# Layer 0's first input chunks: load order, place of the token splits, order of the first products, and three more banks

## The edit

- Loads: the first weight chunk is issued once the first two thirds of the tokens have landed, the second once all have, and chunks 2 to 5 each once the chunk two before it has landed. The second part of the constants is issued ahead of chunk 4 instead of behind chunk 1; VectorE waits for it ahead of the first rotation instead of ahead of the layer. GpSimd issues the loads of the p rows and the router behind its squares instead of ahead of them.
- Splits: ScalarE splits four token tiles ahead of the first cast instead of one; VectorE splits a tile two copies behind its copy out of PSUM, ahead of its first cast; the vector and state copies come ahead of that cast, `more_squares` behind it.
- Products: for chunks 0 and 1 TensorE does the two products with high weights once the high part is there, slice by slice for both tiles in chunk 0, and the products with low weights once the low part is. The statistic comes between the two chunks.
- Banks: tiles 3, 4 and 5 of the layer go to banks 4, 5 and 6 instead of into the ring of three. The transposes of the p rows, which use banks 4 to 7, come behind chunk 4 instead of behind chunk 1. Chunks 2 to 13 of layer 0 are written out instead of looped.

```diff
@@ -306,7 +306,7 @@
         epsb = sb("epsb", [128, 1])
         sgate = sb("sgate", [128, 1])
         eps_done, pprod = sem("eps_done"), sem("pprod")
-        ms_ready = sem("ms_ready")
+        ms_ready, in_x0 = sem("ms_ready"), sem("in_x0")
 
         def x_at(norm, j):
 
@@ -316,6 +316,12 @@
                 return x_ready, 8 * (norm // 3 - 1) + j + 1
             base = {0: 1, 1: TB[0]["o"], 2: TB[0]["down1"], 4: TB[1]["o"]}[norm]
             return tile_taken, base + j + 1
+
+        IN_BANK = {TB[0]["in"] + 3: 4, TB[0]["in"] + 4: 5, TB[0]["in"] + 5: 6}
+
+        def in_bank(p):
+
+            return IN_BANK.get(p, p % RING)
 
         def turn_of(norm):
 
@@ -395,7 +401,7 @@
             sp.dma_start(con[:, 0:256], A["constants"][:, 0:256]).then_inc(in_id, 16)
             xp = A["x_prompt"].rearrange("b t f -> (b t) f")
             xs = A["x_sample"].rearrange("b t f -> (b t) f")
-            sp.dma_start(xtok[:, 0:2, :], xp[0:2 * TT, :].rearrange("(i p) f -> p i f", p=TT)).then_inc(in_x, 16)
+            sp.dma_start(xtok[:, 0:2, :], xp[0:2 * TT, :].rearrange("(i p) f -> p i f", p=TT)).then_inc(in_x0, 16)
             sp.dma_start(xtok[0:SEQ - 2 * TT, 2, :], xp[2 * TT:SEQ, :]).then_inc(in_x, 16)
             sp.dma_start(xtok[SEQ - 2 * TT:TT, 2, :], xs).then_inc(in_x, 16)
 
@@ -407,9 +413,13 @@
                 win = rows(A["w_in"][l], 8)
                 if l == 0:
                     for i in range(14):
+                        if i < 2:
+                            sp.wait_ge(*((in_x, 32) if i else (in_x0, 16)))
+                        elif i < RAW:
+                            sp.wait_ge(raw_landed[i - 2], 16)
+                        if i == 4:
+                            sp.dma_start(con[:, 256:], A["constants"][:, 256:]).then_inc(in_con, 16)
                         load(b["in"] + i, win[:, :, 256 * i:256 * i + 256])
-                        if i == 1:
-                            sp.dma_start(con[:, 256:], A["constants"][:, 256:]).then_inc(in_con, 16)
                 else:
                     for i in range(2):
                         load(b["in"] + i, win[:, :, 256 * i:256 * i + 256])
@@ -500,14 +510,14 @@
 
             pp = A["p_prompt"].rearrange("l b t f -> (b t) l f")
             ps_ = A["p_sample"].rearrange("l b t f -> (b t) l f")
+            pool.memset(ub[:, :, 0:2], 0.0).then_inc(pad_done, 1)
+            pool.wait_ge(pad_done, 1)
+            squares(0)
             for i in range(2):
                 pool.dma_start(ptok[:, i, :].rearrange("p (l f) -> p l f", l=2), pp[TT * i:TT * i + TT]).then_inc(in_p, 16)
             pool.dma_start(ptok[0:80, 2, :].rearrange("p (l f) -> p l f", l=2), pp[2 * TT:SEQ]).then_inc(in_p, 16)
             pool.dma_start(ptok[80:88, 2, :].rearrange("p (l f) -> p l f", l=2), ps_).then_inc(in_p, 16)
             pool.dma_start(wrr[:, :].rearrange("p (k n) -> p k n", n=NE), A["w_router"][0].rearrange("(k p) n -> p k n", p=128)).then_inc(in_wr, 16)
-            pool.memset(ub[:, :, 0:2], 0.0).then_inc(pad_done, 1)
-            pool.wait_ge(pad_done, 1)
-            squares(0)
             for l in range(DEPTH):
                 t = TB[l]
 
@@ -805,9 +815,9 @@
             nc.scalar.activation(idr[:, :], ident, ACT.Copy).then_inc(idr_done, 1)
             act.wait_ge(eps_done, 1)
             act.wait_ge(tile_taken, 1)
-            split_x(0, range(0, 1))
+            split_x(0, range(0, 4))
             cast(0)
-            split_x(0, range(1, 8))
+            split_x(0, range(4, 8))
             cast(1)
             for l in range(DEPTH):
                 b, t = CB[l], TB[l]
@@ -816,7 +826,7 @@
                 root(mixn)
                 for i in range(1, 14):
                     cast(b["in"] + i + AHEAD)
-                    if l == 0 and i == 2:
+                    if l == 0 and i == 5:
                         act.wait_ge(p_ready, 1)
                         nc.scalar.activation(ph[:, :, :], PS[:, 4:8, 0:T], ACT.Copy).then_inc(p_hi, 1)
                 act.wait_ge(a32, l + 1)
@@ -1271,26 +1281,31 @@
             def take(p, dst, in1, op=ALU.mult, turns12=0):
 
                 dve.wait_ge(tile_ready, p + 1 + turns12)
-                v.tensor_tensor(dst, PS[:, p % RING, 0:T], in1, op).then_inc(tile_taken, 1)
+                v.tensor_tensor(dst, PS[:, in_bank(p), 0:T], in1, op).then_inc(tile_taken, 1)
 
 
             v.memset(epsb[:, :], EPS).then_inc(eps_done, 1)
             dve.wait_ge(tile_ready, 1)
             v.tensor_copy(vec[:, 0:56], PS[:, 0, 0:56]).then_inc(tile_taken, 1)
+            def first_split(j):
+
+                dve.wait_ge(tile_taken, 2 + j)
+                split_x(0, 0, j)
+
             for j in range(KT):
                 dve.wait_ge(tile_ready, 2 + j)
                 v.tensor_copy(x[:, j, :], PS[:, (1 + j) % RING, 0:T]).then_inc(tile_taken, 1)
-                dve.wait_ge(tile_taken, 2 + j)
-            cast(0)
-            for j in range(KT):
-                split_x(0, 0, j)
-            more_squares()
+                if j >= 2:
+                    first_split(j - 2)
+            first_split(6)
+            first_split(7)
             dve.wait_ge(tile_ready, 10)
             v.tensor_copy(vec[:, 56:80], PS[:, 9 % RING, 128:152]).then_inc(dve_chain, 1)
             n_chain[0] += 1
             v.tensor_copy(cst[:, :, :, :].rearrange("p l k c -> p (l k c)"), PS[:, 9 % RING, 0:128]).then_inc(tile_taken, 1)
+            cast(0)
+            more_squares()
             cast(1)
-            dve.wait_ge(in_con, 16)
 
             for l in range(DEPTH):
                 b, t = CB[l], TB[l]
@@ -1345,6 +1360,8 @@
                         if i == 8:
                             dve.nop().then_inc(y_conv, 1)
                     elif i in (9, 10):
+                        if l == 0 and i == 9:
+                            dve.wait_ge(in_con, 16)
                         rope(Qt, i - 9, 2 * l + 1)
                     elif i in (11, 12):
                         rope(Kt, i - 11, 2 * l + 2)
@@ -1722,6 +1739,62 @@
                     if n == 0 and norm is not None:
                         stat(norm)
 
+            def tiles_hi(c, p, ks, ns):
+
+                for k in ks:
+                    for n in ns:
+                        at = 256 * k + 128 * n
+                        wh = whi[:, c % CAST, at:at + 128]
+                        ins = mm(PS[:, in_bank(p + n), 0:T], wh, xht[:, k, :], start=k == 0, stop=False)
+                        if k == 0 and n == 0:
+                            ins.then_inc(chunk_begun, 1)
+                        mm(PS[:, in_bank(p + n), 0:T], wh, xlt[:, k, :], start=False, stop=False)
+
+            def tile_lo(c, p, n):
+
+                for k in range(KT):
+                    at = 256 * k + 128 * n
+                    ins = mm(PS[:, in_bank(p + n), 0:T], wlo[:, c % CAST, at:at + 128], xht[:, k, :],
+                             start=False, stop=k == KT - 1)
+                ins.then_inc(tile_ready, 1)
+
+            def first_in():
+
+                p = TB[0]["in"]
+                free(p)
+                free(p + 1)
+                pe.wait_ge(hi_done, 1)
+                for k in range(KT):
+                    pe.wait_ge(xl_ready, k + 1)
+                    tiles_hi(0, p, (k,), (0, 1))
+                ready(0)
+                tile_lo(0, p, 0)
+                tile_lo(0, p, 1)
+                stat(0)
+                free(p + 2)
+                pe.wait_ge(hi_done, 2)
+                tiles_hi(1, p + 2, range(KT), (0,))
+                tiles_hi(1, p + 2, range(KT), (1,))
+                ready(1)
+                tile_lo(1, p + 2, 0)
+                tile_lo(1, p + 2, 1)
+
+            def in_chunk(i):
+
+                p = TB[0]["in"] + 2 * i
+                ready(i)
+                for n in range(2):
+                    if i in (3, 4) and 2 * i + n < 9:
+                        pe.wait_ge(tile_taken, TB[0]["in"] + 2 * i + n - 5)
+                    elif i > 2:
+                        pe.wait_ge(tile_taken, p + n - RING + 1)
+                    for k in range(KT):
+                        at = 256 * k + 128 * n
+                        ins = three(PS[:, in_bank(p + n), 0:T], whi[:, i % CAST, at:at + 128],
+                                    wlo[:, i % CAST, at:at + 128], xht[:, k, :], xlt[:, k, :], k == 0, k == KT - 1,
+                                    n == 0 and k == 0)
+                    ins.then_inc(tile_ready, 1)
+
             def stat(norm):
 
                 pe.wait_ge(sq_ready, norm + 1)
@@ -1737,7 +1810,8 @@
             pe.wait_ge(in_id, 16)
             pe.wait_ge(in_vec, 64)
             nc.tensor.transpose(PS[:, 0, 0:56], vrow, con[0:56, C_ID:C_ID + 56]).then_inc(tile_ready, 1)
-            pe.wait_ge(in_x, 48)
+            pe.wait_ge(in_x0, 16)
+            pe.wait_ge(in_x, 32)
             for j in range(KT):
                 out = free(1 + j)
                 for i in range(3):
@@ -1755,21 +1829,25 @@
 
             for l in range(DEPTH):
```

(32 more changed lines are left out.)

## What the kernel has to compute

```python
def mixer(xn, conv_buf, ret_state, pos, w_in, conv_w, w_conv_out, w_ret_out, w_o, log_gamma):
    z = xn @ w_in                      # 1024 x 5632, the stage that the change touches
    cb, cc, ch, q, k, v, g, ga, gr = jnp.split(z, cuts, axis=-1)
    conv_out, new_buf = short_conv(cc * ch, conv_buf, conv_w)
    a = (cb * conv_out) @ w_conv_out
    q = rope(q, pos); k = rope(k, pos) * (RET_DK ** -0.5)
    o, new_state = retention(q, k, v, ret_state, log_gamma)
    r = (silu(g) * group_norm(o)) @ w_ret_out
    m = sigmoid(ga) * a + sigmoid(gr) * r
    return m @ w_o, new_buf, new_state

for i in range(2):
    mix, nb, ns = mixer(rms_norm(x, norm_mix_g[i]), ...)
    x = x + mix
    hn = rms_norm(x, norm_ffn_g[i])
    x = x + (swiglu(hn, ...) if i == 0 else moe(hn, ...))   # top 2 of 8 experts
    gate = sigmoid(rms_norm(x, norm_ple_g[i]) @ w_ple_gate[i])
    x = x + gate * (p[i] @ w_ple[i])
```

## The kernel as it stood

| | |
|---|---|
| time, median of 3 runs (lowest, highest) | 1839.54 us (1837.26, 1840.51) |
| profiled execution, its own time | 1839.91 us |
| span of its profile | 1837.9 us |
| mean granted TensorE clock | 0.983 |
| busy in the span: PE, PEld, DVE, ACT, POOL | 97%, 86%, 78%, 58%, 8% |
| chain that ended last: PE, DVE, ACT, DMA | 88%, 7%, 2%, 1% |
| HBM read | 476.83 MB |

### One profiled run, no edit

One profiled execution on the slowest core, in us unless ns is written; L12 is line 12 of the kernel. 1 busy time (PEld: TensorE's weight loads), 2 busy tenths in 40 slices (PEclk: granted clock), 3 DMA queues, 4 the chain that ended last, 5 costly groups with the idle time before them and its releaser, 6 DMA issues.

```text
span 1837.9 us, 27954 instructions
## 1 busy us (share of the span) xinstructions
PE 1779.7 (97%) x10609; PEld 1574.4 (86%) x10609; DVE 1433.2 (78%) x1317; ACT 1070.3 (58%) x869; POOL 143.0 (8%) x153
## 2 busy tenths in 40 slices
PE   5999999999989999899999999999999999999987
PEld 5989999999989899778888888888888888888866
DVE  5774776556687746588898988988988989989885
ACT  3324544334543345377777776777777677767763
POOL 3101220000231022200000000000000000000002
PEclk9999999999999999899999999999999999999998
DMA  9555455655655544299999999999999999999950
GB/s 298 186 163 155 145 178 168 197 184 160 206 161 173 160 144 155 87 331 366 340 348 364 341 359 339 361 357 331 357 368 329 358 351 347 355 342 360 366 213 24
DMA packets 278305, 483.70 MB, mean 263 GB/s; under 512 B 7952, under 2 KB 126944, under 8 KB 278236
## 3 DMA queue, kind: packets, MB, share of 16 engines
q1 hardware_dynamic: 275159, 473.06, 74.2%
q0 software_dynamic: 2880, 9.56, 1.9%
q10 hardware_dynamic: 196, 0.11, 0.0%
HBM read 476.83 MB, written 5.87 MB: 263 GB/s over the span
## 4 chain that ended last, share of the span: by engine, by line
PE 88%; DVE 7%; ACT 2%; issue 1%; DMA 1%; POOL 0%; SPq 0%; DVEq 0%; ACTq 0%; POOLq 0%
PE PS L1557 11%; PE PS L1561 11%; PE PS L1560 11%; PE PS L1703 10%; PE PS L1706 10%; PE PS L1707 10%; PE PS L1575 6%; PE PS L1578 6%; PE PS L1579 6%; DVE wlo L1233 3%; ACT whi L780 1%; PE PS L1537 1%; PE PS L1587 1%; PE PS L1798 1%; DMA raw<-in_w_in 1%
## 5 line engine op out<-in xcount | busy, mean ns | idle before, releaser
L1233 DVE TENSOR_TENSOR wlo<-raw,whi 128x2048 fp32r<-128x2048 f32 x450 | 1037.1, 2308 | 250.7 <-ACT whi L780 245.0
L780 ACT ACTIVATE whi<-raw 128x2048 fp32r<-128x2048 f32 x450 | 862.3, 1918 | 416.3 <-PE PS L1703 194.3
L1703 PE MATMUL PS<-xh,whi 128*128 128x264 f32 x1280 | 375.4, 293 | 20.2 <-DVE xl L1239 16.7
L1706 PE MATMUL PS<-xl,whi 128*128 128x264 f32 x1280 | 370.1, 289 | 0.0
L1707 PE MATMUL PS<-xh,wlo 128*128 128x264 f32 x1280 | 369.7, 289 | 0.0
L1557 PE MATMUL PS<-whi,xh 128*128 128x512 f32 x896 | 354.2, 395 | 1.0 <-DVE wlo L1233 0.9
L1561 PE MATMUL PS<-whi,xl 128*128 128x512 f32 x896 | 350.4, 391 | 0.0
L1560 PE MATMUL PS<-wlo,xh 128*128 128x512 f32 x896 | 349.2, 390 | 0.0
L1703 PEld LDWEIGHTS PS<-xh,whi 128*128 128x128 f32 x1280 | 248.7, 194 | 22.5 <-issue 8.3
L1706 PEld LDWEIGHTS PS<-xl,whi 128*128 128x128 f32 x1280 | 249.1, 195 | 0.3
L1707 PEld LDWEIGHTS PS<-xh,wlo 128*128 128x128 f32 x1280 | 247.6, 193 | 0.0
(11 more groups left out here) (263 smaller groups left out, 1700.1 us busy)
## 6 DMA issues: line engine op xcount, KB each, us to landing
raw<-in_w_exp_gu SPq DMA_DIRECT2D x224, 1024.0 KB, 5.8
raw<-in_w_exp_down SPq DMA_DIRECT2D x112, 1024.0 KB, 5.6
raw<-in_w_in SPq DMA_DIRECT2D x44, 1024.0 KB, 5.2
raw<-in_w_dense_gu SPq DMA_DIRECT2D x28, 1024.0 KB, 5.1
raw<-in_w_dense_down SPq DMA_DIRECT2D x16, 896.0 KB, 5.2
raw<-in_w_o SPq DMA_DIRECT2D x8, 1024.0 KB, 5.1
raw<-in_w_ple_gate SPq DMA_DIRECT2D x8, 1024.0 KB, 5.2
scr<-in_state_ret POOLq DMA_DIRECT2D x8, 512.0 KB, 4.8
```

The lines of the kernel that those rows point to most:

```text
L780: nc.scalar.activation(whi[:, c % CAST, :], raw[:, c % RAW, :], ACT.Copy).then_inc(hi_done, 1)
L1233: v.tensor_tensor(wlo[:, c % CAST, :], raw[:, c % RAW, :], whi[:, c % CAST, :].bitcast(F32), ALU.subtract).then_inc(lo_done, 1)
L1703: ins = mm(out, wh, ah, start=first, stop=False)
L1706: mm(out, wh, al, start=False, stop=False)
```

## A guess before measuring

It took TensorE to bound the first layer's input stage once the first weights are in. Chunk 2 5.7 us earlier plus 1.5 us of low clock no longer met made 7.2 us: 1832.3 us forecast, range 1828.5 to 1836.5.

## On the chip

The edit hardly moved the run time (-0.3%).

| | before | after |
|---|---|---|
| time, median of 12 runs each (lowest to highest) | 1838.86 us (1836.92 to 1845.26) | 1833.93 us (1829.70 to 1839.40) |
| span of the profile | 1837.9 us | 1832.0 us |
| mean granted TensorE clock | 0.983 | 0.983 |
| busy PE, PEld, DVE, ACT, POOL | 97%, 86%, 78%, 58%, 8% | 97%, 86%, 78%, 58%, 8% |
| HBM read | 476.83 MB | 476.83 MB |

The ratio of after to before is 0.997, with a 95% interval of 0.9957 to 0.9982: 5.5 us faster, between 3.3 and 7.9 us (the medians are 4.9 us apart).

A forecast was written before the change was run, and what follows sets the result against it.

The forecast's parts named there:

- That time gained ahead of the third chunk passes to the end of the stage: First layer's input stage: TensorE, busy 10.00 of 10.00 us in window 90:100, sets its end, so earlier gains pass through.
- The start of the products near 15.5 us: First weight chunk: high cast ends near 15.5 us and TensorE starts high-weight products there, about 6.5 us earlier.
- Chunk 2 starts near 30 instead of 35.65: Input stage after the first two chunks: chunk 2 starts near 30 instead of 35.65 us, a gain of 5.7 us.
- 1.5 us of low clock: Some 15 products behind the wait for the take, 0.22 us each against 0.12, no longer slow: 1.5 us more gained.
- The way to the other side: Chunks 2 to 5 delayed by serial load waits and p and state rows; TensorE starves 8 us and more, about 1841 us.
- The total: Whole kernel: 7.2 us less, 1832.3 us, range 1828.5 to 1836.5; chance of faster by over 0.2% 0.86.

## Review

### Why the prediction was right in its total, and wrong in two of its steps

**The main cause of the measured gain.** TensorE starts its products 3.4 us earlier (18.84 against 22.22 us) and no longer stands still for the take of the first tile behind them; both are needed. With the three added banks taken out of the changed kernel, TensorE started just as early, stood 3.66 us ahead of the fourth tile, ran 15 products at the low clock behind that, and the whole kernel took as long as before (ratio 1.0004, 0.999 to 1.0018). With the banks alone, on the kernel before, the input stage ended 2.5 us earlier, and with all the rest but without them 1.5 us; together it is 7.0 us. The gain is not a sum of parts: undone one by one in the changed kernel, the banks cost 5.5 us of stage end, the order of the first products 3.9, the place of the token splits 2.2 and the order of the loads 2.1, 13.7 us in all. Each figure is of one trace, and the number of products at the low clock behind the first wait differs between them: 0.9 us of the 2.1, 0.4 us each of the 2.2 and the 5.5 and 0.2 us of the 3.9 go back to that, and the banks alone lost 0.8 us to it.

**That time gained ahead of the third chunk passes to the end of the stage: right.** The third chunk (chunk 2, as they are counted from 0) began at 33.12 us instead of 41.06, and the stage ended at 106.19 instead of 113.22. The 0.9 us between the two differences is the p transposes, which only moved, as the prediction said.

**The start of the products near 15.5 us: wrong by 3.3 us.** Three things were missed. Taking the weights off the queues did not bring the tokens in at 8.5 us: the wait on their first part ended at 9.85 us, and the first transpose waited for the small gain vectors until 10.84 us, against 10.82 before. The first chunk then landed at 15.1 us and not at 13 to 14, since its load could be issued only at 9.87 us. And the high cast, which ended at 17.05 us, did not set the start: the second tile's bank still held the last token tile, whose copy stood on VectorE behind splits that waited for ScalarE's cast, and ended at 18.74. Two rows of VectorE after show it, the split with its wait and the copy:

```profile
17.55 0.84 DVE L1249 SCALAR_TENSOR_TENSOR xl<-x,vec,xh 128x264 fp32r<-128x264 f32 x1 [1.23 <-ACT xh L796]
18.32 0.42 DVE L1297 COPY x<-PS 128x264 f32<-128x264 f32 x1
```

With the second tile in another bank, TensorE started with the end of the cast, at 17.50 us. The Trainium skill, "PSUM — Partial Sum Buffer", section "PSUM bank collisions raise a hardware error", asks for semaphore guards by bank (or by a quarter of the partitions of a bank) and not by address. The wait here is of that kind, one for the bank, and it put the start 1.8 us behind the cast; as both tiles lie at the same columns, a guard by address would have waited as long. No run here shows a collision. Before the change, too, the start hung on VectorE: the low part was ready at 21.2 us, but the wait that ended last, at 22.22 us, was for the token splits behind it. The 32 products with high weights then took 5.6 us and not the 6.5 forecast (15.5 to 22), which gave 0.9 us of the late start back.

**"Chunk 2 starts near 30 instead of 35.65": wrong at both ends.** The product that waited until 35.65 us is the first of the fourth tile, the second half of chunk 1. Chunk 2 began at 41.06, behind that tile and the p transposes. And after the change it began at 33.12 and not at 30. Chunk 2 before was taken 4.5 us too early (5.4 less the 0.9 of the p transposes) and chunk 2 after 3.1 us too early, so the difference stood at 5.7 us where it was 7.0. The 1.5 us of low clock, which the prediction added to it, are already contained in the 7.0, and made up for the rest: 7.2 us forecast. That the total came out right is luck in so far: the errors cancelled.

**1.5 us of low clock no longer met: right in size, put at the wrong place of the sum.** It lies ahead of chunk 2, so it is a part of the 7.0 us and no term beside them. Before, 15 products soon behind the wait of 1.75 us were 0.22 us apart instead of 0.12. After, none are behind the first stretch; without the banks 15 are again.

**The way to the other side, loads that leave TensorE without weights: did not happen, by 0.6 us.** The order of loads held back the fifth chunk (index 4): ScalarE waited 7.55 us for it and began its cast at 39.43 us, against 35.61 us with the loads issued as before, where it waited for no load there. Its low cast ended at 43.67 us, 1.1 us before TensorE came to it at 44.73. A nearer wait stood behind it: VectorE took the seventh tile, which frees the bank of the tenth, from 46.62 us on (0.4 us), and TensorE came to the tenth at 47.63. With the second tile in another bank TensorE came earlier, and there it did wait, for 0.1 us. The prediction did not estimate this room.

**The total.** Forecast 1832.3 us (7.2 less), measured 1833.93 us, by the ratio 5.5 us less (3.3 to 7.9). The 7.0 us of the stage lie inside this interval, so nothing has to have been given back. In the two profiles the lead is 7.0 us at the end of the stage and 5.7 us where the first layer's state goes out. These are rows of the timelines of POOL, of before and of after:

```profile
164.13 0.76 POOL L562 DMA_DIRECT2D out_ret_prompt<-scr  x1 [0.88 <-ACT scr L850]
```

```profile
158.40 0.76 POOL L572 DMA_DIRECT2D out_ret_prompt<-scr  x1 [0.64 <-ACT scr L860]
```

The retention stage between took 50.9 us before and 52.2 us after, at a granted clock of 0.97 and 0.93 (windows of before and of after: busy us and count of PE, PEld, DVE, ACT and POOL, granted clock, DMA share, GB/s):

```profile
113.00:162.00 49.00, 47.80 (x309) 39.62 (x309) 27.83 (x43) 13.32 (x24) 4.89 (x6) 0.97 0.53 161
```

```profile
106.00:157.00 51.00, 49.81 (x313) 41.61 (x314) 27.87 (x43) 13.32 (x24) 4.94 (x7) 0.93 0.50 155
```

In six variants that differ only ahead of this stage it took 52.0, 52.9, 53.8, 50.9, 50.7 and 50.7 us. The early starters among them are not the slow ones: with the second tile in another bank the stage began at 105.79, earliest of all, and took 50.7. The slowest, 53.8 us with the loads issued as before, had a granted clock of 0.91 in this stage (window 108 to 162 us); with the second tile in another bank it was 0.96 (105.8 to 156.5 us). So these 1.3 us look like scatter of the clock and not a cost of the change; with one profile for each kernel that is likely, not shown.

### What to carry to other kernels

An earlier start of the first engine in a pipeline is worth only as much as there are buffers up to the first release: find the time at which the first buffer comes free (here the take behind the reciprocal root), and count the work that fits ahead of it. Before forecasting from a wait in a trace, count the instructions to see which tile it belongs to. For changes of some microseconds in 1800, read a fixed instruction behind the stage in each trace: single times scattered by more than the parts to be told apart.

### What the runs showed of the hardware

- The number of products at the low clock after the first wait was not the same in runs whose TensorE had the same work up to there: 15 with the change and 19 with its added banks taken out (idle before: 2.0 us in both), 17 before and 25 with only the banks added (idle 5.7 and 5.5 us). At 0.10 us each that moves a stage by up to 0.8 us without any change in the work.
- A load that waits for another's landing left the queues empty for a while. Around the issue of the first weight load at 9.87 us the rates of the kernel after fell to nothing (GB/s in 40 slices of the first 15 us; slices 28 and 29 are 10.1 to 10.9 us):

```profile
GB/s 0 0 0 0 25 179 273 33 98 247 313 220 218 190 202 153 164 120 153 122 157 111 113 87 111 107 100 23 0 137 158 194 377 382 382 336 369 377 347 330
```

  The first 128 KB of constants, issued at 0.75 us on idle queues, took 2.2 us to land. The Trainium skill, "DMA: Bandwidth & Descriptors", section "Anatomy of one DMA — SWDGE (gpsimd) path", puts the fixed part of one transfer at about 2.0 us for loads issued by GpSimd; this one, issued by SyncE, is near it with its transfer included.
- The small gain vectors (28 KB in four loads) landed at 10.8 us in the kernel before, with 1 MB weight loads beside them, and at 10.8 us after, without. Over all eight traces it was 10.8 to 11.3 us with (three) and 10.3 to 10.9 us without (five), so the weight loads cost them some tenths of a us at most. What holds them back was not tried.
